# Moving three elementwise products of the gated recurrence from VectorE to GpSimd, and its first score step into the middle of a weight piece

### Which function is being tuned?

```python
def _gla_chunk(state, q, k, v, logf):
    L = q.shape[2]
    G = jnp.cumsum(logf, axis=2)
    g_mid = G[:, :, L // 2][:, :, None]
    g_last = G[:, :, L - 1][:, :, None]
    scores = jnp.einsum('bhtd,bhsd->bhts', q * jnp.exp(G - g_mid), k * jnp.exp(g_mid - G))
    scores = jnp.where(jnp.tril(jnp.ones((L, L), dtype=bool)), scores, 0.0)
    o = jnp.einsum('bhts,bhsv->bhtv', scores, v) + jnp.einsum('bhtd,bhdv->bhtv', q * jnp.exp(G), state)
    new_state = jnp.swapaxes(jnp.exp(g_last), 2, 3) * state + jnp.einsum(
        'bhsd,bhsv->bhdv', k * jnp.exp(g_last - G), v)
    return new_state, o

def _hgrn2(h, layer, state, w_in, lower_bounds, out_gain, w_out):
    q, f, i, g = jnp.split(h @ w_in, ...)
    fg = lb + (1.0 - lb) * jax.nn.sigmoid(f.astype(F32))
    k = 1.0 - fg
    logf = jnp.log(fg)
    o, state = _chunked_scan(_gla_chunk, state, (heads(q), heads(k), heads(i), heads(logf)), CHUNK)
    o = _rmsnorm(o, out_gain)
    return (o * jax.nn.silu(g.astype(F32))).astype(h.dtype) @ w_out, state

# x = x + mix;  x = x + (silu(gate) * up) @ w_down, with gate, up = split(_rmsnorm(x) @ w_gu)
```

### What was edited?

The products `gate`, `q_scale` and `ke` are made by GpSimd, in a new function `head` that is called for each head; `coef` and `fac` stay on VectorE, at piece 6. On TensorE the scores and the turned keys of the first pair of a head are issued in the middle of piece 1 of the next head (after the second of its four products) and no longer after piece 0; for the last head they keep their place. ScalarE's copy of the first turned keys and VectorE's masking of the first scores move from step 0 to step 1. The transfers that GpSimd issues in the first block come after its heads 0, 1 and 7.

```diff
 # TensorE
-                if u < n:
+                if 0 < u < n:
                     scores(b, h, u)
                     turn_keys(b, h, u)
...
+            def first_pair(b, h):
+                scores(b, h, 0)
+                turn_keys(b, h, 0)
...
                     piece(b, T, slot(b, t), P_HEAD * h + u, u % RING, half, KT, h_hi, h_lo,
-                          KT * b if u in (0, 2) and not recur else None)
+                          KT * b if u in (0, 2) and not recur else None,
+                          (lambda: first_pair(b, h - 1)) if u == 1 and recur else None)
...
                     products(T, s, ring, kk, k, k == tiles - 1, part_hi, part_lo)
+                    if between is not None and kk == 1:
+                        between()
...
                     if u < P_HEAD:
                         recurrence(b, h, u)
+                    if u == 0:
+                        first_pair(b, h)
 # ScalarE
-                if u < n:
+                if u == (0 if isinstance(h, int) and h == HEADS - 1 else 1):
+                    keys_by_frame(b, h, 0)
+                if 0 < u < n:
                     keys_by_frame(b, h, u)
...
-                        wait(act, coef_ready, G)
 # VectorE
+                if u == (0 if isinstance(h, int) and h == HEADS - 1 else 1):
+                    keep_scores(b, h, 0)
                 if 0 <= u - 1 < n:
                     next_states(b, h, u - 1)
-                if u < n:
+                if 0 < u < n:
                     keep_scores(b, h, u)
...
-                    if u == P_HEAD - 2:
-                        scales(b, T, h, recur)
-                    if u == P_HEAD - 1:
-                        dve.wait_ge(sig_g_ready, G + 1)
-                        wait(dve, oscale_ready, G - 1)
-                        nc.vector.tensor_tensor(gate[:, par, 0:T], g_norm[:, 0:T], sig_g[:, 0:T], ALU.mult).then_inc(gate_ready, 1)
+                    if u == 6:
+                        dve.wait_ge(e_ready, 3 * G + 3)
...
+                        nc.vector.tensor_tensor(coef[:, :, 0:2], last_pos, next_mid, ALU.mult).then_inc(coef_ready, 1)
+                        dve.wait_ge(coef_ready, G + 1)
+                        nc.vector.tensor_tensor(fac[:], coef[:, :, 0:2], coef[:, :, 1:3], ALU.mult).then_inc(fac_ready, 1)
 # GpSimd
+            def head(b, T, h, par):
+
+                G = HEADS * b + h
+                pool.wait_ge(sig_g_ready, G + 1)
+                wait(pool, oscale_ready, G - 1)
+                nc.gpsimd.tensor_tensor(gate[:, par, 0:T], g_norm[:, 0:T], sig_g[:, 0:T], ALU.mult).then_inc(gate_ready, 1)
+                pool.wait_ge(e_ready, 3 * G + 1)
+                wait(pool, qe_ready, G)
+                nc.gpsimd.tensor_tensor(q_scale[:, 0:T], e_pos[:, 0:T], xrstd[:, 0:T], ALU.mult).then_inc(q_scale_ready, 1)
+                pool.wait_ge(e_ready, 3 * G + 2)
+                pool.wait_ge(kf_ready, G + 1)
+                if not (isinstance(h, int) and h == 0):
+                    pool.wait_ge(k_turned, pair_no(b, h - 1, pairs_of(b)))
+                nc.gpsimd.tensor_tensor(ke[:, 0:T], kf[:, 0:T], e_neg[:, 0:T], ALU.mult).then_inc(ke_ready, 1)
```

More of the change, by code:

```diff
@@ L455, in products, with piece @@
                     last_mm[0] = pe.matmul(o, w_lo[:, ring, kk, :], hh, start=False, stop=stop)
-            def piece(b, T, s, n, ring, j, tiles, part_hi, part_lo, part_wait=None):
+            def piece(b, T, s, n, ring, j, tiles, part_hi, part_lo, part_wait=None, between=None):
                 pe.wait_ge(w_lo_ready, PIECES * b + n + 1)
@@ L1053, in log_sums @@
                                         ALU.subtract).then_inc(grel_ready, 1)
[L1055 to L1075, removed]
             def head(b, T, h, recur, par):
@@ L1117, in head @@
                             low_squares(b, h - 1)
-                    if u == P_HEAD - 2:
-                        scales(b, T, h, recur)
-                    if u == P_HEAD - 1:
-                        dve.wait_ge(sig_g_ready, G + 1)
-                        wait(dve, oscale_ready, G - 1)
-                        nc.vector.tensor_tensor(gate[:, par, 0:T], g_norm[:, 0:T], sig_g[:, 0:T], ALU.mult).then_inc(gate_ready, 1)
+                    if u == 6:
+                        dve.wait_ge(e_ready, 3 * G + 3)
+                        if recur:
+                            dve.wait_ge(smid_ready, state_no(b, h, 0))
+                        if recur:
+                            dve.wait_ge(qhat_ready, G)
+                            dve.wait_ge(kh_ready, G)
+                        last_pos = e_pos[:, 0:TB].rearrange("p (a c t) -> p a c t", a=PAIRS, t=CH)[:, :, :, CH - 1]
+                        next_mid = e_mid[:, 1:2 * PAIRS + 1].rearrange("p (a c) -> p a c", c=2)
+                        nc.vector.tensor_tensor(coef[:, :, 0:2], last_pos, next_mid, ALU.mult).then_inc(coef_ready, 1)
+                        dve.wait_ge(coef_ready, G + 1)
+                        nc.vector.tensor_tensor(fac[:], coef[:, :, 0:2], coef[:, :, 1:3], ALU.mult).then_inc(fac_ready, 1)
                 dve.wait_ge(pieces_done, PIECES * b + P_HEAD * (h + 1))
@@ L1135, in head @@
                 dve.wait_ge(qe_ready, G + 1)
-                dve.wait_ge(coef_ready, G + 1)
                 nc.vector.tensor_tensor(relative, second, coef[:, :, 0:1].broadcast_to([P, PAIRS, CH]), ALU.mult).then_inc(qhat_ready, 1)
@@ L1431, in block_program @@
             def block_program(b, T):
+                head(b, T, 0, 0)
                 if first(b):
-                    pool.wait_ge(ke_ready, 1)
                     hand_on(carried[0:1])
-                    pool.wait_ge(ke_ready, 2)
+                head(b, T, 1, 1)
+                if first(b):
                     hand_on(carried[1:3])
-                    pool.wait_ge(ke_ready, HEADS)
+                with pool.Fori(0, (HEADS - 2) // 2) as i:
+                    for odd in range(2):
+                        head(b, T, 2 * i + 2 + odd, odd)
+                if first(b):
                     hand_on(carried[3:])
```

### What did one profiled run look like?

One profiled execution on the slowest core, in us unless ns is written; L12 is line 12 of the kernel. 1 busy time (PEld: TensorE's weight loads), 2 busy tenths in 40 slices (PEclk: granted clock), 3 DMA queues, 4 the chain that ended last, 5 costly groups with the idle time before them and its releaser, 6 DMA issues.

```text
span 2628.6 us, 52492 instructions
## 1 busy us (share of the span) xinstructions
PE 2560.6 (97%) x16420; PEld 2333.6 (89%) x16420; DVE 1786.4 (68%) x3149; ACT 1236.1 (47%) x2195; POOL 66.7 (3%) x64
## 2 busy tenths in 40 slices
PE   7999989999999999999999999999999999999998
PEld 7999989999988887998987888899997888799897
DVE  6666587877756677666666676766665676776565
ACT  5444464433444556443435555544344554644343
POOL 3000000000010000000010000000001000000001
PEclk9999999999999999999999999999999999999999
DMA  5321345645542224665653223666554222467474
GB/s 185 97 60 56 115 148 178 203 161 180 176 141 79 72 76 133 212 211 162 218 156 98 72 76 89 217 183 220 159 179 143 73 76 75 159 194 226 150 228 140
DMA packets 203409, 379.64 MB, mean 144 GB/s; under 512 B 23168, under 2 KB 23200, under 8 KB 203056
## 3 DMA queue, kind: packets, MB, share of 16 engines
q1 hardware_dynamic: 202896, 369.73, 45.2%
q0 software_dynamic: 384, 8.44, 0.9%
HBM read 331.67 MB, written 52.74 MB: 146 GB/s over the span
## 4 chain that ended last, share of the span: by engine, by line
PE 67%; DVE 3%; issue 2%; ACT 2%; DMA 1%; SPq 0%; ACTq 0%; DVEq 0%; POOL 0%; POOLq 0%
PE ps L453 12%; PE ps L455 12%; PE ps L454 12%; PE ps L545 8%; PE ps L546 8%; PE ps L547 8%; PE ps_s L331 1%; PE ps_s L547 1%; PE ps_s L545 1%; PE ps_s L546 1%; DMA w_raw<-w_all 1%; PE ps_u L356 1%; PE ps_o L371 1%; PE ps_o L366 1%; DVE w_lo L953 1%
## 5 line engine op out<-in xcount | busy, mean ns | idle before, releaser
L545 PE MATMUL ps<-h,g_hi 128*128 128x256 f32 (+1 forms) x2112 | 606.3, 287 | 27.7 <-DVE ebuf L1291 8.1
L547 PE MATMUL ps<-h,g_lo 128*128 128x256 f32 (+1 forms) x2112 | 602.4, 285 | 0.0
L546 PE MATMUL ps<-h,g_hi 128*128 128x256 f32 (+1 forms) x2112 | 602.4, 285 | 0.0
L953 DVE TENSOR_TENSOR w_lo<-w_raw,w_hi 128x512 fp32r<-128x512 f32 x512 | 353.3, 693 | 229.7 <-ACT w_hi L773 228.2
L453 PE MATMUL ps<-h_hi,w_hi 128*128 128x512 f32 (+1 forms) x1280 | 470.0, 367 | 16.5 <-DVE h_lo L958 9.7
L773 ACT ACTIVATE w_hi<-w_raw 128x512 fp32r<-128x512 f32 x512 | 317.2, 624 | 325.3 <-PE ps L455 309.5
L454 PE MATMUL ps<-h_lo,w_hi 128*128 128x512 f32 (+1 forms) x1280 | 451.5, 353 | 0.0
L455 PE MATMUL ps<-h_hi,w_lo 128*128 128x512 f32 (+1 forms) x1280 | 451.4, 353 | 0.0
L453 PE MATMUL ps<-a_hi,w_hi 128*128 128x512 f32 (+1 forms) x1200 | 427.9, 357 | 5.9 <-DVE a_lo L1021 2.5
L545 PEld LDWEIGHTS ps<-h,g_hi 128*128 128x128 f32 x2112 | 399.6, 189 | 38.0 <-DVE ebuf L1291 14.7
L454 PE MATMUL ps<-a_lo,w_hi 128*128 128x512 f32 (+1 forms) x1200 | 421.9, 352 | 0.0
(11 more groups left out here) (182 smaller groups left out, 3405.9 us busy)
## 6 DMA issues: line engine op xcount, KB each, us to landing
w_raw<-w_all SPq DMA_DIRECT2D x516, 256.0 KB, 2.6
g_raw<-w_all SPq DMA_DIRECT2D x286, 256.0 KB, 3.5
g_x<-kept_sum SPq DMA_DIRECT2D x132, 256.0 KB, 3.5
g_hi<-kept_hi SPq DMA_DIRECT2D x132, 256.0 KB, 2.8
g_lo<-kept_lo SPq DMA_DIRECT2D x132, 256.0 KB, 3.1
kept_sum<-g_x SPq DMA_DIRECT2D x44, 256.0 KB, 3.0
kept_hi<-g_hi SPq DMA_DIRECT2D x44, 256.0 KB, 2.5
kept_lo<-g_lo SPq DMA_DIRECT2D x44, 256.0 KB, 2.7
```

The costliest lines, as they stand in the source:

```text
L545: pe.matmul(out, g_hi[:, o, k, :].bitcast(F32R), hh, start=(k == 0 and not more), stop=False, skip_group_check=True)
L546: pe.matmul(out, g_hi[:, o, k, :].bitcast(F32R), hl, start=False, stop=False, skip_group_check=True)
L547: mm = pe.matmul(out, g_lo[:, o, k, :].bitcast(F32R), hh, start=False, stop=last, skip_group_check=True)
L953: nc.vector.tensor_tensor(w_lo[:, r, :, :], w_raw[:, r, :, :], w_hi[:, r, :, :].bitcast(F32), ALU.subtract).then_inc(w_lo_ready, 1)
```

### How fast was the old version?

| | before |
|---|---|
| time, median | 2630.57 us |
| profiled execution, its own time | 2630.57 us |
| profiled execution, span | 2628.6 us |
| granted TensorE clock, mean (full speed is 1) | 0.998 |
| TensorE busy | 2560.6 us (97%) |
| VectorE busy | 1786.4 us (68%) |
| ScalarE busy | 1236.1 us (47%) |
| GpSimd busy | 66.7 us (3%) |

### What was predicted before the run?

TensorE was taken to bound the kernel, busy 2560.6 of 2628.6 us. Minus 5 us of waits for `qe` and 2 to 4 us of restarts summed to minus 7 us, 0.3%: 2624 us, range 2612 to 2638 us.

### Did it help?

The edit cost 0.72% of the run time.

The changed kernel took 2648.94 us (2647.77 to 2651.22), the kernel before in the same rounds 2630.56 us: 1.0072 of the time, 95% interval 1.0051 to 1.0091, 18.4 us slower. Measured once more later, beside the kernel before, it took 1.0066 of its time (1.0049 to 1.0083, 16.3 us). It is slower, though by less than 2%.

A forecast was written before the change was run, and what follows sets the result against it.

The forecast's parts named there:

- TensorE bounds the stretch, and only its waits count: Whole kernel: TensorE is busy 2560.6 of 2628.6 us, so VectorE's work counts only where TensorE waits for it.
- TensorE's waits for `qe` and the unexplained ones at the first scores, 7.6 us, are all there is to win, and go: First score step of a head: 5.1 us for `qe` in six heads, 2.5 us without a named releaser.
- Both moves give slack: Products to GpSimd and first scores half a piece later, about 1.4 us: waits for `qe` should go, minus 5 us.
- The products off VectorE bring `kh` about a microsecond earlier: VectorE, each head: with three products off it, `kh`, which began at 844.05, could come about a microsecond earlier.
- The strongest way to a slower end: GpSimd slows VectorE; first scores' masking about 0.5 us late for second pair, about 28 heads: plus 14, less 5, 2640 us.

### Why was the prediction wrong?

The prediction was 2624 us, 7 us faster, with a range up to 2638 us. The change cost 16 to 18 us. **The main cause is the moved masking of the first pair: VectorE masks the first scores only behind `a_lo`, the low part of the output, and the split of a weight piece; TensorE needs them for the second pair, and it waits for them in 18 heads, 13.3 us by the list of waits.** Two pairs of kernels differ in nothing but the place of the masking. With the first pair moved and nothing put on GpSimd, the time was 1.0043 of the time before with the late masking (and the same waits, 13.4 us) and 0.9970 with the old one. With the products on GpSimd as well it was 1.0066 and 0.9986. So the late masking costs 0.7 to 0.8%, about 20 us, whichever engine makes the products. It costs only as VectorE gets there late: with GpSimd filling the tiles and no product made, VectorE was far enough ahead at the late place, and the kernel took 0.9933. The rest of the first pair's move won 8 us of that back, and by the same four ratios the products on GpSimd added 4 to 6 us, a share that the intervals leave uncertain.

Times below are counted in one head of the second block, from the start of `e_pos`, the ScalarE operation from which a head's last operands are made.

- *TensorE bounds the stretch, and only its waits count.* Right. VectorE's length matters through what TensorE waits for.
- *TensorE's waits for `qe` and the unexplained ones at the first scores, 7.6 us, are all there is to win, and go.* Right in kind and nearly in size: 1.3 us of them are left. With the masking at its old step and the products on VectorE, the move of the first pair won 0.3% (2625.36 us), about the 7 us foreseen.
- *Both moves give slack.* This is the step that failed, twice. First, the move of the scores was counted from their inputs only: TensorE starts them half a piece later, at 6.42 and not 5.36 us, so VectorE has more time for their inputs. But the second pair stayed where it was, and TensorE needs the masked first scores before it. What was added ahead of the first scores was taken from behind them, and the masking was also put behind two operations of 0.69 us. It ended at 9.84 us and not at 8.23 us; before, TensorE had gone on 0.75 us after it was done.
- *The products off VectorE bring `kh` about a microsecond earlier.* This is the second failure: `kh` came 0.2 us later (5.10 against 4.90 us). VectorE shed three products that had cost it about 0.6 us each from start to start, waited 0.4 us for `e_mid`, which had been hidden behind them, and was then held in `coef` and `fac`, two products of 8 columns, on average for 0.77 and 1.25 us instead of 0.16 and 0.17 us. With the products alone on GpSimd the kernel took 1.0005 of the time: the forecast relief was nothing. Nor was `kh` the operand to time: the scores that TensorE started there read `qe` and `ke`, and `kh` is read by the turning of the keys behind them.
- *The strongest way to a slower end: the masking comes 0.5 us late in 28 heads, 2640 us.* A late masking is what happened, at 0.73 us by the list in 18 heads and with 0.27 us more in each for `kx`, ScalarE's copy of the turned keys. But its condition was wrong. It made GpSimd's hold on VectorE the cause; the masking is nearly as late, 9.63 us, with nothing on GpSimd. What GpSimd added was a `y`, the output, 0.2 us later, behind which ScalarE's copy of the keys comes later too: with the first pair moved, TensorE waited for it in 18 heads when the products were on GpSimd, at either place of the masking, and in 3 when they were on VectorE. So a late masking came true for another reason than the forecast gave, and that is luck. It stood two microseconds above the range, when its arithmetic needed only the order of VectorE's program, which the diff showed.

### What carries over to other kernels?

When a step is moved to give its inputs more time, follow its result too: find who reads it next, and count what is left from the new start through every operation that now stands ahead of the reader on its in-order engine. Here the first scores started about 1 us later, and their masking ended 1.6 us later where 0.75 us had been to spare.

Before work is moved from VectorE to GpSimd, count what VectorE then does beside it. Here two tiny operations with both inputs in SBUF ended only when GpSimd's product did, and the long record of a tiny operation was the sign. VectorE's busy time counts that hold as work (1786.4 us before, 1781.7 us after), so it doesn't show what was shed.

### What did the runs show of the hardware?

A product of 8 columns on VectorE took 1.25 us when it started just after a GpSimd product of 512 columns, and ended within 0.03 us of it; with GpSimd filling the same tile, which reads nothing, it took 0.17 us. VectorE's `v_t`, which reads one input from PSUM, took its usual 0.69 us though in one head of the second block it started at 840.44 us, while `gate` was running on GpSimd (839.54 to 840.82 us). There is a sign of the other way too: `q_scale`, which started while VectorE was splitting a weight piece, took 1.53 us on average, where `gate` took 1.32 us. The Trainium skill has this in "SBUF — State Buffer", section "SBUF: two separate sides": VectorE with two SBUF inputs and GpSimd share a pair of ports, as "an exclusive lock, not a bandwidth split", against GpSimd operations that read SBUF. By that rule the one that comes second waits for the whole of the other; the ends of `coef` and `fac` agree. For GpSimd's side no run here shows the whole wait: in that head 0.38 us of the split were left when `q_scale` began, and it took about 0.2 us longer than `gate`.

The granted clock fell in short stretches that differ between executions of one kernel: from 1040 to 1060 us it was 0.74 in one execution of the changed kernel and 0.91 in another. In the changed kernel's profiled execution, after the second block's output projection (window, TensorE busy, the others, granted clock, share of transfers, GB/s):

```profile
1045.00:1050.00 5.00, 2.36 (x14) 2.16 (x15) 3.88 (x8) 2.17 (x4) 0.00 (x0) 0.83 0.30 105
1050.00:1055.00 5.00, 4.37 (x20) 4.08 (x20) 4.66 (x9) 3.86 (x7) 0.00 (x0) 0.50 0.01 2
1055.00:1060.00 5.00, 5.00 (x26) 4.41 (x24) 2.70 (x5) 1.55 (x3) 0.00 (x0) 0.64 0.44 117
```

TensorE, busy until then, stood idle for 2.6 us of the first window, and the clock went to half, 1.2 of 2.4 GHz. The kernel before has such a stretch after the same projection, shorter (0.66 from 1035 to 1040 us, 1.00 beside it). Its own time ranged from 2629.37 us at a mean clock of 0.997 to 2637.68 us at 0.993 over 19 executions, so that single executions of these kernels can't be told apart below about 8 us.
